# Rotary halves exchanged by DMA in the attention stage of a two-layer decoder trunk

### What does this kernel compute?

```python
def rope(x, positions):                      # HEAD_DIM = 128, half = 64
    half = HEAD_DIM // 2
    inv = ROPE_THETA ** (-jnp.arange(half, dtype=jnp.float32) / half)
    ang = positions.astype(jnp.float32)[:, None] * inv[None, :]
    cos = jnp.cos(ang)[None, :, None, :]
    sin = jnp.sin(ang)[None, :, None, :]
    xf = x.astype(jnp.float32)
    x1, x2 = xf[..., :half], xf[..., half:]
    return jnp.concatenate([x1 * cos - x2 * sin, x2 * cos + x1 * sin], axis=-1).astype(x.dtype)

def moba_mixer(h, w_qkv, w_o):               # 8 heads, blocks of 256, top 3 past blocks + own
    qkv = (h @ w_qkv).reshape(B, S, 3, N_HEADS, HEAD_DIM)
    q, k, v = rope(qkv[:, :, 0], pos), rope(qkv[:, :, 1], pos), qkv[:, :, 2]
    k_mean = jnp.mean(kb.astype(jnp.float32), axis=3)
    gate = jnp.einsum('bhsd,bhnd->bhsn', q.astype(jnp.float32), k_mean)
    _, sel = lax.top_k(jnp.where(past, gate, NEG_INF), 3)
    # softmax over the own block (causal) and the selected past blocks, times v
    return out @ w_o

def reference(x, ...):                       # x: (8, 2048, 1024) float32
    h = x
    h = h + gmlp_mixer(rms_norm(h, ...), ...)       # layer 0
    h = h + conv_ffn(rms_norm(h, ...), ...)
    h = h + moba_mixer(rms_norm(h, ...), ...)       # layer 1
    h = h + conv_ffn(rms_norm(h, ...), ...)
    return rms_norm(h, final_norm)
```

### Which lines change?

The query and value units of heads 1 to 7 alternate, and head 0's order changes too. ScalarE makes one whole copy of a rotated unit into one of three buffers (r1), and the PSUM bank is free from then on. Two DMAs of the sync engine bring the exchanged halves from there to r2. VectorE's cosine product is made in place in r1, two steps later; GpSimd does the rest as before, but for head 0's later units, whose sum VectorE makes. Head 0's units use four banks. Turned outputs, gate and mask rows move by about a step, and in heads 0 to 6 they come behind the product with the values. The mask rows are held in two pieces. The first value pass of the kernel takes two token chunks in turn for each slice of its weights, and the weight loads behind it wait for one more piece of the input.

```diff
@@ -133,8 +133,8 @@
 STEPS = [(t, n) for t in TILES for n in range(2 * t + 2)]
 NS = len(STEPS)
 
-UNITS = [("k", 0), ("k", 1), ("k", 2), ("k", 3), ("q", 2), ("q", 3), ("q", 0), ("q", 1), ("v", 0), ("v", 1), ("v", 2), ("v", 3)]
-UNITS_FIRST = [("k", 0), ("v", 0), ("k", 1), ("v", 1), ("k", 2), ("v", 2), ("q", 0), ("q", 1), ("q", 2), ("k", 3), ("q", 3), ("v", 3)]
+UNITS = [("k", 0), ("k", 1), ("k", 2), ("k", 3), ("q", 2), ("v", 0), ("q", 3), ("v", 1), ("q", 0), ("v", 2), ("q", 1), ("v", 3)]
+UNITS_FIRST = [("k", 0), ("v", 0), ("k", 1), ("v", 1), ("k", 2), ("v", 2), ("q", 2), ("k", 3), ("q", 3), ("q", 0), ("q", 1), ("v", 3)]
 
 
 def units(h):
@@ -147,6 +147,11 @@
 
 def rotated(h):
     return [u for u in range(12) if units(h)[u][0] != "v"]
+
+
+def summed_by_vector(h, u):
+
+    return h == 0 and u >= 6
 
 
 def valued(h):
@@ -186,17 +191,17 @@
     x = []
     if i == 0 and h == 0:
         x.append(("flip", 0))
-    if i == (1 if h == 7 else 0) and h not in (0, 4):
+    if i == 1 and h not in (0, 4):
         x.append(("out", h - 1, 3))
-    if i == 3:
+    if i == (3 if h == 7 else 4):
         x.append(("out", h, 0))
-    if i == 8:
+    if i == (8 if h == 7 else 9):
         x.append(("out", h, 1))
-    if i == (13 if h == 7 else 15):
+    if i == (13 if h == 7 else 16):
         x.append(("out", h, 2))
-    if h < 7 and i == 13:
+    if h < 7 and i == 14:
         x.append(("gate", h + 1))
-    if h < 7 and i == 17:
+    if h < 7 and i == 18:
         x.append(("flip", h + 1))
     if h == 7 and i in (11, 17):
         x.append(("stat", (i - 11) // 6))
@@ -228,7 +233,10 @@
     bank, before, last = {}, {}, {}
     b = 1
     for user in order:
-        b = user[2] % 2 if user[0] == "unit" else 1 - b
+        if user[:2] == ("unit", 0):
+            b = user[2] % 4
+        else:
+            b = user[2] % 2 if user[0] == "unit" else 1 - b % 2
         bank[user], before[user], last[b] = b, last.get(b), user
     return bank, before
 
@@ -601,19 +614,34 @@
             mm = e.matmul(bank[:, 0:512], lhsT=ones[:, :], rhs=sq3[p == 3][:, c, :], start=c == 0, stop=c == 7)
         mm.then_inc(stat_mm.sem, 1)
 
+    def pe_v_first(e):
+
+        pe_stat_first(e, "0a", pb[FIRST_BANK["0a"]])
+        for n, p in enumerate(FIRST):
+            for k in CHUNKS:
+                wt, landed, value = slab("Wv0_%d" % (k // 4), 0)
+                wv = wt[:, :].rearrange("p (k c) -> p k c", k=4)
+                if n == 0 and k % 4 == 0:
+                    e.wait_ge(landed, value)
+                e.wait_ge(*y_done(0, p, k))
+                for ch in (2 * n, 2 * n + 1):
+                    mm = e.matmul(pb[ch], lhsT=yT[:, k, ch * 128:ch * 128 + 128], rhs=wv[:, k % 4, :], start=k == 0, stop=k == 7)
+                    if k == 7:
+                        mm.then_inc(v_mm.sem, 1)
+                if k == 3 and n < 3:
+                    pe_stat_first(e, FIRST[n + 1], pb[FIRST_BANK[FIRST[n + 1]]])
+
     def pe_v(e, half):
-        for vb in range(4):
+        if half == 0:
+            pe_v_first(e)
+        for vb in range(1 if half == 0 else 0, 4):
             wv = []
             for kh in range(2):
                 wt, landed, value = slab("Wv%d_%d" % (vb, kh), half)
                 wv.append(wt[:, :].rearrange("p (k c) -> p k c", k=4))
             for ch in CHUNKS:
                 t0 = half * 1024 + ch * 128
-                starts = {0: "0a", 2: "0b", 4: "1a", 6: "1b"} if half == 0 else {0: 2, 4: 3}
-                fresh = starts.get(ch) if vb == 0 else None
-                early = {0: "0a", 1: "0b", 3: "1a", 5: "1b"}
-                if half == 0 and vb == 0 and ch in early:
-                    pe_stat_first(e, early[ch], pb[FIRST_BANK[early[ch]]])
+                fresh = {0: 2, 4: 3}.get(ch) if vb == 0 else None
                 if vb > 0:
                     e.wait_ge(v_gelu.sem, v_gelu.at[half, vb - 1, ch])
                 elif half > 0:
@@ -793,11 +821,11 @@
 
         before = BEFORE[user]
         if before is None:
-            e.wait_ge(dn_add.sem, dn_add.at[0, 1, 6 + BANK[user], 3])
+            e.wait_ge(dn_add.sem, dn_add.at[0, 1, (6, 7, 2, 3)[BANK[user]], 3])
             return
         what, at = before[0], before[1:]
         if what == "unit" and units(at[0])[at[1]][0] != "v":
-            e.wait_ge(r1_ok.sem, r1_ok.at[at])
+            e.wait_ge(copied.sem, copied.at[at])
         elif what == "unit":
             e.wait_ge(vh_ok.sem, vh_ok.at[at])
         elif what == "gate":
@@ -896,8 +924,11 @@
     def pe_score(e, h, i):
         t, n = STEPS[i]
         c0, s, g = first_col(t, n), h % 2, h * NS + i
-        if i == 0:
-            e.wait_ge(rope_ok.sem, rope_ok.at[h, rotated(h)[-1]])
+        if n == 0:
+            e.wait_ge(rope_ok.sem, rope_ok.at[h, max(place(h, "q", t), place(h, "k", t))])
+        if g == 1:
+            for u in (10, 11):
+                e.wait_ge(*((vh_ok.sem, vh_ok.at[0, u]) if u in valued(0) else (copied.sem, copied.at[0, u])))
         if g >= 2:
             e.wait_ge(p_exp.sem, p_exp.at[(g - 2) // NS, (g - 2) % NS])
         for j in range(2):
@@ -945,9 +976,12 @@
                     pe_score(e, *ahead)
                 for c in chunks_in(h, i):
                     pe_chunk(e, h + 1, c)
+                if h < 7:
+                    pe_pv(e, h, i)
                 for extra in extras_in(h, i):
                     pe_extra(e, *extra)
-                pe_pv(e, h, i)
+                if h == 7:
+                    pe_pv(e, h, i)
             for extra in extras_behind(h):
                 pe_extra(e, *extra)
 
@@ -1093,10 +1127,9 @@
         if u in rotated(h):
             k = h * 8 + rotated(h).index(u)
             e.wait_ge(unit_mm.sem, unit_mm.at[h, u])
-            if k >= 2:
-                e.wait_ge(rope_ok.sem, rope_ok.at[RU[k - 2]])
-            e.activation(out=r2[0:64, k % 2, :], in_=bank_of("unit", h, u)[64:128, :], func=AF.Copy).then_inc(swapped.sem, 1)
-            e.activation(out=r2[64:128, k % 2, :], in_=bank_of("unit", h, u)[0:64, :], func=AF.Copy).then_inc(swapped.sem, 1)
+            if k >= 3:
+                e.wait_ge(rope_ok.sem, rope_ok.at[RU[k - 3]])
+            e.activation(out=r1[k % 3][:, :], in_=bank_of("unit", h, u)[:, :], func=AF.Copy).then_inc(copied.sem, 1)
         kind, tt = units(h)[u]
         if kind == "v":
             if h == 0 and u == valued(0)[0]:
@@ -1359,12 +1392,11 @@
     def dve_rope(e, h, u):
 
         k, at = h * 8 + rotated(h).index(u), ts(units(h)[u][1])
-        e.wait_ge(swapped.sem, swapped.at[h, u])
+        e.wait_ge(low_moved[k % 2].sem, low_moved[k % 2].at[h, u])
+        e.wait_ge(high_moved[k % 2].sem, high_moved[k % 2].at[h, u])
         if k == 0:
             e.wait_ge(cos_in.sem, cos_in.last)
-        if k >= 2:
-            e.wait_ge(rope_ok.sem, rope_ok.at[RU[k - 2]])
-        e.tensor_tensor(out=r1[:, k % 2, :], in0=bank_of("unit", h, u)[:, :], in1=cosT[:, at], op=ALU.mult).then_inc(r1_ok.sem, 1)
+        e.tensor_tensor(out=r1[k % 3][:, :], in0=r1[k % 3][:, :], in1=cosT[:, at], op=ALU.mult).then_inc(r1_ok.sem, 1)
 
     def dve_key_sums(e, h, tt):
         e.wait_ge(rope_ok.sem, rope_ok.at[h, place(h, "k", tt)])
@@ -1374,11 +1406,27 @@
             e.wait_ge(km_sum.sem, km_sum.at[h, 3])
             e.tensor_scalar(out=kmb[:, :], in0=km32[:, :], scalar1=1.0 / 256, scalar2=None, op0=ALU.mult).then_inc(km_ok.sem, 1)
 
+    def dve_rope_sum(e, h, u):
+        kind, tt = units(h)[u]
+        k = h * 8 + rotated(h).index(u)
+        e.wait_ge(r2_ok.sem, r2_ok.at[h, u])
+        e.wait_ge(r1_ok.sem, r1_ok.at[h, u])
+        e.tensor_tensor(out=(qT if kind == "q" else kT)[h % 2][:, ts(tt)], in0=r1[k % 3][:, :], in1=r2[:, k % 2, :],
+                        op=ALU.add).then_inc(rope_ok.sem, 1)
+
     def dve_unit(e, h, u):
+        if h == 0 and u > 0 and u - 1 in rotated(h) and summed_by_vector(h, u - 1) and u not in rotated(h):
+            dve_rope_sum(e, h, u - 1)
         if u in rotated(h):
             dve_rope(e, h, u)
+            if h == 0 and u - 1 in rotated(h) and summed_by_vector(h, u - 1):
+                dve_rope_sum(e, h, u - 1)
+        if h == 0:
+            dve_key_sums_of(e, h, u)
+
+    def dve_key_sums_of(e, h, u):
         for tt in TILES:
-            if u == place(h, "k", tt) + 2:
+            if u == place(h, "k", tt) + (2 if h == 0 else 1):
                 dve_key_sums(e, h, tt)
 
     def dve_gates(e, h):
@@ -1402,7 +1450,8 @@
         e.wait_ge(flip_mm.sem, flip_mm.at[h])
         if h > 0:
             e.wait_ge(mask_out.sem, mask_out.at[h - 1])
-        e.tensor_copy(out=mrow[:, :], in_=bank_of("flip", h)[0:8, :].bitcast(BF16)).then_inc(mrow_ok.sem, 1)
+        for j in range(2):
+            e.tensor_copy(out=mrow[j][:, :], in_=bank_of("flip", h)[0:8, :].bitcast(BF16)[:, j * 512:(j + 1) * 512]).then_inc(mrow_ok.sem, 1)
 
     def dve_masks(e, h, i):
 
@@ -1461,9 +1510,7 @@
         for u in range(12):
             dve_unit(e, 0, u)
             if u == 0:
```

(53 more changed lines are left out.)

### Where does the old version spend its time?

How to read it: one execution, slowest core, us unless ns; L and a number is a source line. 1 busy time by engine, 2 the same in 40 slices (tenths; PEclk the granted TensorE clock), 3 DMA queues, 4 the chain that set the end, 5 groups by cost and what they waited for, 6 DMA issues and landing times.

```text
span 1763.8 us, 30258 instructions; the slowest of 8 cores (1761.7 to 1763.8 us)
## 1 busy us (share of the span) xinstructions
PE 1658.0 (94%) x9471; PEld 829.2 (47%) x9650; DVE 1305.8 (74%) x2151; ACT 1008.2 (57%) x1615; POOL 253.1 (14%) x281
## 2 busy tenths in 40 slices
PE   6999999999999999999688889888899999999997
PEld 2454444444444444444355553555444444444445
DVE  4485558659996599977566666666789992599967
ACT  4451243239982188853467762777669870388832
POOL 0000000000001100000545541444000000100000
PEclk9999999999999999999999999999999999999999
DMA  6764344432212442121132233223122212522114
GB/s 144 158 123 71 61 82 74 72 60 44 42 25 46 97 73 37 30 68 25 18 57 50 47 56 57 45 48 50 27 37 42 40 26 46 89 37 37 26 48 144
DMA packets 46523, 104.01 MB, mean 59 GB/s; under 512 B 3424, under 2 KB 21856, under 8 KB 45984
## 3 DMA queue, kind: packets, MB, share of 16 engines
q0 software_dynamic: 20736, 68.17, 23.1%
q1 hardware_dynamic: 25632, 33.90, 7.6%
HBM read 159.59 MB, written 10.62 MB: 97 GB/s over the span
## 4 chain that ended last, share of the span: by engine, by line
PE 83%; DVE 5%; issue 5%; ACT 5%; DMA 1%; POOL 0%; DVEq 0%; ACTq 0%; SPq 0%; POOLq 0%
PE pb L715 17%; PE pair L715 17%; PE pair L641 6%; PE pb L736 4%; PE pair L736 4%; PE pb L839 4%; PE pair L784 4%; PE pb L784 4%; PE pb L627 3%; PE pb L880 3%; PE pb L693 3%; PE pair L627 3%; PE pair L693 3%; PE pb L929 2%; PE pair L905 2%
## 5 line engine op out<-in xcount | busy, mean ns | idle before, releaser
L715 PE MATMUL pair<-yT,wslot 128*128 128x512 bf16 x1380 | 309.6, 379 | 1.5
L715 PE MATMUL pb<-yT,wslot 128*128 128x512 bf16 x1380 | 309.4, 379 | 1.6
L1304 DVE SCALAR_TENSOR_TENSOR tu<-au,cst,tu 128x512 f32<-128x512 f32 x352 | 262.9, 747 | 15.4 <-ACT tu L1068 4.9
L1304 DVE SCALAR_TENSOR_TENSOR tg<-ag,cst,tg 128x512 f32<-128x512 f32 x352 | 262.3, 745 | 5.7 <-ACT tg L1068 5.3
L1509 POOL DMA_DIRECT2D wslot<-wts x134 | 72.8, 544 | 1273.3 <-PE pb L715 542.2
L715 PEld LDWEIGHTS pb<-yT,wslot 128*128 128x128 bf16 x1408 | 137.7, 98 | 166.5 <-issue 0.6
L715 PEld LDWEIGHTS pair<-yT,wslot 128*128 128x128 bf16 x1408 | 137.7, 98 | 166.1 <-issue 0.2
L1113 ACT ACTIVATE pT<-pair 128x1024 bf16<-128x1024 f32 (+1 forms) x160 | 149.8, 938 | 97.9 <-PE pair L905 95.9
L839 PE MATMUL pb<-yT,wslot 128*128 128x512 bf16 x496 | 125.3, 382 | 28.9 <-ACT attnT L1119 19.6
L1348 DVE TENSOR_TENSOR actT<-tg,tu 128x512 bf16<-128x512 f32 x176 | 120.1, 684 | 0.0
L641 PE MATMUL pair<-yT,wslot 128*128 128x512 bf16 x496 | 118.2, 379 | 2.0 <-ACT uT L1033 1.2
(11 more groups left out here) (155 smaller groups left out, 2579.1 us busy)
## 6 DMA issues: line engine op xcount, KB each, us to landing
wslot<-wts POOLq DMA_DIRECT2D x104, 512.0 KB, 5.9
wslot<-wts POOLq DMA_DIRECT2D x22, 352.0 KB, 4.3
mrep<-maskrows SPq DMA_DIRECT2D x8, 768.0 KB, 10.1
outT<-hT SPq DMA_DIRECT2D x6, 1024.0 KB, 4.2
hT<-xT SPq DMA_DIRECT2D x4, 1024.0 KB, 20.1
hT<-xT SPq DMA_DIRECT2D x2, 2048.0 KB, 25.1
mrep<-maskrows SPq DMA_DIRECT2D x8, 512.0 KB, 5.9
more<-wts POOLq DMA_DIRECT2D x10, 352.0 KB, 13.0
```

What stands on the lines that cost most here:

```text
L715: mm = e.matmul(pb[bank], lhsT=wu[:, k, b, :], rhs=yT[:, k, ts(tt)], start=k == 0, stop=k == 7)
L1304: e.scalar_tensor_tensor(out=t[:, i, :], in0=a[:, lo:lo + 512], scalar=cw(l, chunk, k), in1=t[:, i, :], op0=ALU.mult, op1=ALU.add).then_in ...
```

### How fast was the old version?

| what | value |
|---|---|
| median of 3 runs | 1765.95 us (1765.4 to 1767.89) |
| profiled execution | 1765.34 us, span of its slowest core 1763.8 us |
| granted TensorE clock, mean of each core | 0.995 to 0.996 |
| TensorE (PE) busy | 1658.0 us, 94% |
| VectorE (DVE) busy | 1305.8 us, 74% |
| ScalarE (ACT) busy | 1008.2 us, 57% |
| GpSimd (POOL) busy | 253.1 us, 14% |
| PE busy, 865 to 925, 925 to 985, 985 to 1045 us | 48.45, 51.47, 51.18 us |
| PE busy, 1045 to 1105, 1105 to 1165, 1165 to 1225 us | 55.17, 51.26, 53.13 us |
| exchanging copies on ScalarE, 64x512 | 128 of them, 594 and 589 ns each |
| cosine product on VectorE from PSUM, 128x512 | 64 of them, 689 ns each |
| sine product on GpSimd, 128x512 | 64 of them, 1327 ns each |
| mask broadcast of 768 KB, issue to landing | 8 of them, 10.1 us (median) |

### Did it help?

Slower: a run takes 4.5% more time than it did.

The changed kernel takes 1848.84 us in the median of 10 runs, against 1767.29 us for the kernel before, measured beside it. The ratio is 1.0452 (95% interval 1.0438 to 1.0466): 4.5% slower, about 80 us, where 1750 us and a gain had been forecast. The profiled execution took 1845.19 us; the span of its slowest core is 1843.7 us. Comparisons leave out the runs that a slower state of one half of the chip disturbed.

The account below looks back on a forecast made before the run. TensorE was taken to bound the attention stage. Gains 18 + 5 + 8 + 1 = 32 us, less 16 us of losses, net 16 us gained: 1750 us, range 1733 to 1766 us.

Parts of the forecast that it names:

- the price of what the new transfers delay: Attention: masks late at head starts, 2 us in each of seven heads (14 us), plus 2 us for scores.
- The delay at a head's start: Exchange behind mask broadcasts in the sync queue; VectorE blocks at the cosine product ahead of masks: 2 us in seven heads.
- strongest case: Transfers 5 us late at every head, blocked VectorE costing 5.5 us in each of seven: 38 us, about 1772 us.
- the queue: Transfers share the sync engine's queue with mask broadcasts, the last large one issued at 923.12 us and landing about 933 us.
- The turned outputs: Steady heads: with turns placed where a unit is half done, about 18 of 19.6 us of waits for ScalarE's copy go.
- the normalised output and the masks: Steady heads: one full ScalarE copy and VectorE no longer waiting for ScalarE save 5 of the other 13.4 us.
- Scores at a head's start: Scores may wait 0.3 us per head for the later last rotation, 2 us lost.
- Head 0: Four banks and VectorE sharing sums save some 6 of 6.9 us of unit waits, 2 of 3.4 us at the gate.
- The opening pass: The interleaved first value pass may give 1 us.

### Why was the prediction wrong?

The prediction forecast a gain of 16 us, to 1750 us; the kernel took 1848.84 us against 1767.29 us, about 80 us slower (ratio 1.0452). Two steps failed above all: the price of what the new transfers delay, 16 us in all, and the clock behind TensorE's waits, which was in no term.

**Main cause.** The exchange of the rotary halves by transfers carries most of the loss. With the same exchange made by two half-height copies on ScalarE, and everything else of the change kept, the kernel took 1785.89 us (ratio to before 1.0098 instead of 1.0452): about 62 of the 80 us. A transfer of 128 KB takes 2.3 us in the median, but the first four of a head leave while 768 KB and 512 KB of mask rows are being spread over the partitions and, in five of six heads, 512 KB and 256 KB of weights are being loaded; in these six heads they land only 4.6 to 11.2 us after issue. VectorE, which waits for them before its cosine product, stands up to 9.9 us ahead of the masks that TensorE wants, and TensorE then waits up to 7.6 us (35.4 us in six waits).

**The delay at a head's start: mechanism right, size far off.** The prediction named this chain (broadcasts in flight, VectorE blocked at the cosine product, masks late) and priced it at 2 us for each of seven heads. Six waits behind the own-block mask alone average 35.4 / 6 = 5.9 us. That VectorE's place in line hands the delay on was tested with the query units back in their early place: with the cosine product taken up two steps later still, the waits behind the own-block mask fell from 43.6 to 1.5 us, but those behind the other masks grew from 23.8 to 60.0 us and the kernel gained only 17 us, so standing in line is one way for the lateness and not its whole cost. It had kept 38 us for its strongest case, which was to end at about 1772 us (with its 2 us for the scores, 1774 us); the own-block waits alone reached 35.4 us, and the other masks' waits grew from 5.1 to 20.2 us. The measured time lies 75 us above even that case, because the terms below were small or missing too.

**What makes the transfer late: the queue was the wrong reason.** The prediction put it on standing behind the broadcasts in the sync engine's queue. With the transfers issued from ScalarE's own queue the kernel still took 1838.69 us and the first transfer of a head was usable 7.8 us after issue, against 8.4 us in the common queue. With the query units put back in their early place as well, where the weight load is through before the broadcasts are, it took 1836.62 us, and the first transfers still landed 11.2 us after issue, just behind the last piece of the mask rows; in the common queue it was 10.6 us. What delays them is what is moved at the same time. This agrees with the Trainium skill, "DMA: Bandwidth & Descriptors", section "Issuing engines are not separate DMA queues": transfers started from different engines run on the same 16 DMA engines and interleave. In the changed kernel that is the weights as much as the mask rows: the transfers issued at 948.3 and 948.8 us landed at 955.5 and 956.6 us, when the mask rows had been through since 952.1 us and the weights landed at 954.7 and 956.7 us. The prediction did not count the weight loads; how the delay divides between the two was not run.

**The turned outputs: right.** About 18 of the 19.6 us that units waited for the copy of the turned output were to go; no such wait of a unit is left in the trace after. Of the waits behind the normalised output and the masks 5 us were to go as well: the first fell from 8.3 to 6.9 us, but the masks' rose from 5.1 to 20.2 us, besides the 35.4 us.

**Scores at a head's start: size off by ten.** They were to wait 0.3 us for each head, 2 us in all. With the last query unit only two chunks from the end of the head, its product two steps later, and transfer, sine product and sum in a row behind, they waited 22.8 us in six waits, 3.8 us each. With the queries put back in their early place these waits were gone, but the kernel gained only 9 us (1839.81 us), because the masks' waits grew from 55.6 to 67.4 us.

**Head 0: 8 us of gain were forecast, 8 us were lost.** The first score came at 880.7 us instead of 872.7 us. The four banks did free TensorE: its units are through at 864.8 us. But the rotation behind them had become a serial chain: a transfer waits for the sum of two units back, VectorE makes that sum only behind the next cosine product, and that waits for its own transfer. The period is 5.35 us per unit (868.14 minus 862.79 us between two sums in the timeline). With the sums back on GpSimd the gate's wait fell from 11.5 to 4.6 us and the kernel took 1842.14 us. TensorE also waits 3.8 us in head 0 for the normalised input, which VectorE now writes in one run of eight pieces (7.41 us) where it wrote two of four.

**The opening pass: a small gain, somewhat larger than forecast.** It was to give 1 us. TensorE's first instruction of the attention stage starts at 834.7 us instead of 838.4 us in the median of the eight cores, 3.7 us earlier; on the slowest core of each, at 837.3 against 838.4 us. Its two edits were not run apart.

**The clock was not in the sum.** Long waits of TensorE are followed by matmuls at half speed: after 4.28 us without work at 943.5 us, eight 128x512 matmuls take 3.07 us, where eight take 1.89 us a few us later. The granted clock of the steady heads fell from 0.99 to 0.91. Over 491 us at 0.91 and 419 us at 0.99, time not granted is 491 x 0.09 = 44 us against 4 us, but part of it falls where TensorE is idle anyway. What it cost is read from the busy time: over the whole stage the same 3483 matmuls keep TensorE busy 413.1 us instead of 389.7 us, so about 23 us of the 80 are half-speed matmuls, and the other 58 us are idle time. These 23 us are not on top of the 62 us above: with ScalarE's copies in place of the transfers the busy time is 400.7 us, so 12 of them went with the transfers.

**What stays open.** With ScalarE's copies in place of the transfers, the query units back in their early place and head 0's sums back on GpSimd, all three together, the kernel took 1779.21 us (ratio 1.0058), still 10 us above before. Its attention stage takes 469.8 us instead of 453.1 us, with TensorE busy 399.7 us instead of 389.7 us and idle 70.1 us instead of 63.4 us. The cosine product from SBUF, 988 ns instead of 689 ns, and the lower clock (0.95 instead of 0.98) are in that trace; neither was run alone, nor were the steps to which the turned outputs, the gate and the mask rows moved. Whether fewer bulk transfers beside the exchange would save it was not run either.

### What carries over to other kernels?

A transfer in the middle of a per-tile chain has to be priced by its landing beside whatever else is moving at that moment, not by its median, and by every engine that must stand in program order until it lands; moving it to another queue did not take it out of that traffic here. Two copies of 0.6 us on an engine that has room for them can be cheaper than two transfers that keep two other engines waiting. Add to every new wait of TensorE the half-speed stretch behind it, and before giving an in-order engine the last step of a chain, check that the step ahead of it there does not wait for the very buffer that this last step frees.

### What did the runs show of the hardware that had not been expected?

- **VectorE and GpSimd hold each other up when both read from SBUF.** In the changed kernel, in head 0 (timeline: start, us):

```profile
867.53 0.69 DVE L1399 TENSOR_TENSOR r<-r,cosT 128x512 f32<-128x512 f32 x1 [2.98 <-DMA r<-r]
867.57 1.77 POOL L1582 TENSOR_TENSOR r<-r,sinT 128x512 f32<-128x512 f32 x1 [3.57 <-DMA r<-r]
868.14 1.75 DVE L1414 TENSOR_TENSOR kT<-r,r 128x512 bf16<-128x512 f32 x1
```

  The GpSimd product, 1.27 us alone, takes 1.77 us; the sum on VectorE, 0.68 us at the shortest of its five, takes 1.75 us and ends 0.55 us after GpSimd's does (869.89 and 869.34 us). The cosine product out of PSUM took 676 to 692 ns in all 64 cases before; out of SBUF it ranges from 677 to 1795 ns. This agrees with the Trainium skill, "SBUF — State Buffer", section "Who interferes with whom": a VectorE instruction with two SBUF inputs contends with a GpSimd instruction that reads SBUF, and the order of issue decides which of the two is blocked.
- **A second hardware queue did not part small transfers from large ones in flight**: with the query units in their early place the first transfer of a head landed after 10.6 us from the common queue and after 11.3 us from ScalarE's, 2.2 us at best in each.
- **The late transfers land as the bulk around them does, not a fixed time after issue**: at 952.4 and 952.9 us, where the last of the mask rows landed at 952.2 us; at 955.5 and 956.6 us, where the weights landed at 954.7 and 956.7 us.
- **Issuing a transfer can hold ScalarE**: the second transfer of a head's first pair took 2.92 us to issue from its queue, beside the broadcasts, where the median is 0.62 us.
- **ScalarE moves a half of 64 partitions from SBUF to the other 64 in 0.63 us** (627 to 631 ns, 128 times), and from PSUM in 0.59 us.
